# Vectors loaded as tables, x turned first, a last norm turned ahead of its root, and one more early weight load

## The edit

The small vectors are laid side by side in three tables on the way in, so that three DMAs load them. ScalarE's queue issues the identity, then the tables, the rest of the constants and `p`. SyncE's queue issues `x` and then weights at once, without the wait. TensorE turns `x` first, then the tables; `p` is turned inside the first feed-forward. The logarithm for `lru_lambda` moves from the start of the first mixer to the end of the first feed-forward. One more weight block (number 6) is loaded early in each mixture of experts, into a new buffer `SX`; the scratch area for dynamic DMAs is set to 8192 bytes. At the end `XC` times the gain goes to `H` tile by tile as `XC` is written, TensorE turns it without the root, the standard deviations are turned by two one-row matmuls, and the reciprocal is applied per token in the copies out.

```diff
+        SX = sb("SX", [P, SLOT])
...
-        XIN = area(0, 2, D)
-        PIN = area(2048, 4, 256)
+        XIN = area(10240, 2, D)
+        PIN = area(12288, 4, 256)
...
-        OUTT = area(8192, 2, D)
+        OUTT, INVERSE = area(8192, 2, D), area(10240, 2)
...
-        EARLY = [{7: "hot_c", 12: 10240, 13: "h0", 14: "h1", 15: 8192},
-                 {7: 6144, 8: "hot_c", 9: 10240, 10: "xc", 15: 0, 16: 2048, 17: 4096, 19: "h0", 20: "h1"}]
-
-        ISSUED = [(*range(7), 8, 9, 10, 11, 16, 13, 14, 7, 12, 15), ()]
+        EARLY = [{6: "sx", 7: "hot_c", 12: 10240, 13: "h0", 14: "h1", 15: 8192},
+                 {6: "sx", 7: 6144, 8: "hot_c", 9: 10240, 10: "xc", 15: 0, 16: 2048, 17: 4096, 19: "h0", 20: "h1"}]
+
+        ISSUED = [(*range(7), 8, 9, 10, 11, 16, 17, 13, 14, 7, 12, 15), ()]
...
             if place == "hot_c":
                 return (flat(PM[:, 2:4, :]), HIDT)[row]
+            if place == "sx":
+                return SX[:, D * row:D * (row + 1)]
...
                 up(0, after=False)
+                if f == 0:
+                    pe.wait_ge(sig("p_in"), 32)
+                    for l in range(2):
+                        b = fill(f"p{l}", l)
+                        for t in range(2):
+                            for k in range(2):
+                                turn(bank[b][:, (2 * t + k) * P:(2 * t + k + 1) * P], PIN[:, 2 * l + t, k * P:(k + 1) * P],
+                                     full[b] if t == 1 and k == 1 else None)
...
-            pe.wait_ge(cst_in, 16)
-            pe.wait_ge(vec_in, 16 * sum(len(v) for v, _, _ in VEC_GROUPS))
+            pe.wait_ge(sig("ident_in"), 16)
+            pe.wait_ge(x_in, 16)
+            for g in range(2):
+                for t in range(2):
+                    b = fill(f"x{t}{g}", 3 + 2 * t + g, counted=False)
+                    for k in range(4):
+                        turn(bank[b][:, k * P:(k + 1) * P], XIN[:, t, (4 * g + k) * P:(4 * g + k + 1) * P],
+                             full[b] if k == 3 else None)
+            pe.wait_ge(vec_in, 16 * len(VEC_GROUPS))
             for n, (_, _, rows) in enumerate(VEC_GROUPS):
                 fill(f"vec{n}", n)
                 turn(bank[n][:, 0:rows], ROWS_IN[0:rows, n, :], full[n])
-            pe.wait_ge(x_in, 48)
-
-            def turn_tokens(name, b0, src):
-                for t in range(2):
-                    for g in range(2):
-                        b = fill(f"{name}{t}{g}", b0 + 2 * t + g, counted=False)
-                        for k in range(4):
-                            turn(bank[b][:, k * P:(k + 1) * P], src[:, t, (4 * g + k) * P:(4 * g + k + 1) * P],
-                                 full[b] if k == 3 else None)
-
-            for l in range(2):
-                b = fill(f"p{l}", (7, 0)[l])
-                for t in range(2):
-                    for k in range(2):
-                        turn(bank[b][:, (2 * t + k) * P:(2 * t + k + 1) * P], PIN[:, 2 * l + t, k * P:(k + 1) * P],
-                             full[b] if t == 1 and k == 1 else None)
-
-            turn_tokens("x", 3, XIN)
+            pe.wait_ge(cst_in, 16)
...
+                    if g == 0:
+                        emptied(pe, "norm.final")
+                        b = fill("deviations", 7)
+                        for t in range(2):
+                            mm(bank[b][:, t:t + 1], STD[0:1, t * P:(t + 1) * P], ones[0:1, 0:1], t == 0, True,
+                               full[b] if t == 1 else None)
...
+            def set_up():
+
+                step(dve.memset(SC, 0.0))
+                for n, name in enumerate(("c_2", "c_ctx_2")):
+                    ins = dve.tensor_copy(SC[:, :, 30 + n], col[:, COL[name]:COL[name] + 8])
+                ins.then_inc(sig("sc_raw"), 1)
+                for l in range(2):
+                    b = filled(dve, f"p{l}")
+                    dve.tensor_copy(PT(l).rearrange("p k (t n) -> p t k n", t=2),
+                                    bank[b][:, :].rearrange("p (t k n) -> p t k n", t=2, k=2)).then_inc(free[b], 1)
+
             def feed_forward(f, after):
                 scaled_x(f"ffn{f}", after, "ffn_norm", 8 * f)
+                if f == 0:
+                    set_up()
                 if f == 3:
                     modulation_columns()
                 rstd(f"ffn{f}")
...
-            for n, (_, start, rows) in enumerate(VEC_GROUPS):
-                take(f"vec{n}", col[:, start:start + rows], lambda b: b[:, 0:rows])
-
-            step(dve.memset(SC, 0.0))
-            emptied(dve, "vec1")
-            for n, name in enumerate(("c_2", "c_ctx_2")):
-                ins = dve.tensor_copy(SC[:, :, 30 + n], col[:, COL[name]:COL[name] + 8])
-            ins.then_inc(sig("sc_raw"), 1)
-            for l in range(2):
-                b = filled(dve, f"p{l}")
-                dve.tensor_copy(PT(l).rearrange("p k (t n) -> p t k n", t=2),
-                                bank[b][:, :].rearrange("p (t k n) -> p t k n", t=2, k=2)).then_inc(free[b], 1)
-
-            for t in range(2):
-                for g in range(2):
+            for g in range(2):
+                for t in range(2):
                     b = filled(dve, f"x{t}{g}")
                     dve.tensor_copy(XC[:, 4 * g:4 * g + 4, t * P:(t + 1) * P],
                                     halves(b, P)).then_inc(x_ready, 1)
+
+            for n, (_, start, rows) in enumerate(VEC_GROUPS):
+                take(f"vec{n}", col[:, start:start + rows], lambda b: b[:, 0:rows])
+            emptied(dve, "vec2")
 
             def mixer0():
...
+                        if l == 1:
+                            dve.wait_ge(x_ready, X_AT["moe1"] - KT + 1 + k)
+                            ts(H[:, k, 0:S], XC[:, k, 0:S], column("final_norm_2", k), ALU.mult).then_inc(h_ready, 1)
 
                 even()
                 moe(0)
                 odd()
                 moe(1)
-                norm("final", "final_norm_2", 0)
+                b = filled(dve, "deviations")
+                dve.reciprocal(INVERSE, bank[b][:, 0:2]).then_inc(sig("inverse"), 1)
+                dve.wait_ge(sig("inverse"), 1)
                 for g in range(2):
-                    take(f"out0{g}", OUTT[:, 0, g * 512:(g + 1) * 512], lambda b: b[:, :])
+                    b = filled(dve, f"out0{g}")
+                    ts(OUTT[:, 0, g * 512:(g + 1) * 512], bank[b][:, :], INVERSE[:, 0:1], ALU.mult).then_inc(free[b], 1)
 
...
+                if k == 0:
+                    act.wait_ge(sig("sc_raw"), 1)
+                    f(SC[:, :, 30:32], SC[:, :, 30:32], ACT.Silu).then_inc(sig("sc_ready"), 1)
...
+                if k == 0:
+                    step(f(LC[:, 8:12], col[:, COL["lru_lambda"]:COL["lru_lambda"] + 4], ACT.Abs))
+                    step(f(LC[:, 8:12], LC[:, 8:12], ACT.Exp, scale=-1.0))
+                    f(LC[:, 8:12], LC[:, 8:12], ACT.Ln, bias=1.0).then_inc(sig("lam_ln"), 1)
+
+            act.dma_start(cst[:, 0:P], T["const"][:, 0:P]).then_inc(sig("ident_in"), 16)
+            for n, (_, _, rows) in enumerate(VEC_GROUPS):
+                act.dma_start(ROWS_IN[0:rows, n, :], T[f"vec{n}"]).then_inc(vec_in, 16)
+            act.dma_start(cst[:, P:], T["const"][:, P:]).then_inc(cst_in, 16)
+            for l in range(2):
+                act.dma_start(PIN[:, 2 * l:2 * l + 2, :], T["p"][l].rearrange("(t p) f -> p t f", p=P)).then_inc(sig("p_in"), 16)
+
 
             def mixer0():
-                lam = col[:, COL["lru_lambda"]:COL["lru_lambda"] + 4]
-                act.wait_ge(x_ready, X_AT["ffn0"])
-                step(f(LC[:, 8:12], lam, ACT.Abs))
-                step(f(LC[:, 8:12], LC[:, 8:12], ACT.Exp, scale=-1.0))
-                f(LC[:, 8:12], LC[:, 8:12], ACT.Ln, bias=1.0).then_inc(sig("lam_ln"), 1)
                 norm_squares("mix0", "ffn0")
...
-                norm_squares("final", "moe1")
+                for k in range(KT):
+                    act.wait_ge(x_ready, X_AT["moe1"] - KT + 1 + k)
+                    f(SQ[:, k, 0:S], XC[:, k, 0:S], ACT.Square).then_inc(sq_ready, 1)
+                b = filled(act, "norm.final")
+                f(STD[:, 0:S], bank[b][:, 0:S], ACT.Sqrt, bias=const("eps"), scale=1.0 / D).then_inc(free[b], 1)
+                act.wait_ge(sig("inverse"), 1)
                 for g in range(2):
-                    take(f"out1{g}", OUTT[:, 1, g * 512:(g + 1) * 512], view=lambda b: b[:, :])
+                    take(f"out1{g}", OUTT[:, 1, g * 512:(g + 1) * 512], view=lambda b: b[:, :], scale=INVERSE[:, 1:2])
...
             sp.dma_start(XIN, T["x"].rearrange("(t p) f -> p t f", p=P)).then_inc(x_in, 16)
-            for l in range(2):
-                sp.dma_start(PIN[:, 2 * l:2 * l + 2, :], T["p"][l].rearrange("(t p) f -> p t f", p=P)).then_inc(x_in, 16)
...
+                        elif place == "sx":
+                            if l == 1:
+                                filled(sp, "mla.o7")
...
-            sp.wait_ge(vec_in, 16 * sum(len(v) for v, _, _ in VEC_GROUPS))
```

(21 more changed lines are left out.)

## The program it belongs to

```python
def first_block(x, p, ...):
    for layer in range(2):
        x = half_ffn(x, ffn_norm[layer, 0], ffn_w1[layer, 0], ffn_w3[layer, 0], ffn_w2[layer, 0])
        x = x + mixer(rmsnorm(x, mix_norm[layer]), ...)      # gla + rglru, then hgrn2
        x = half_ffn(x, ffn_norm[layer, 1], ffn_w1[layer, 1], ffn_w3[layer, 1], ffn_w2[layer, 1])
        gate = sigmoid(rmsnorm(x, ple_norm[layer]) @ ple_gate[layer])
        x = x + gate * (p[layer] @ ple_proj[layer])
    return rmsnorm(x, final_norm)

def second_block(x, c, ctx, ...):
    for l in range(2):
        h = rms_norm(x, norm_mix[l]) * (1 + sc1) + sh1
        x = x + g1 * (even_layer if l == 0 else odd_layer)(h, hc, ...)
        h2 = rms_norm(x, norm_ffn[l]) * (1 + sc2) + sh2
        x = x + g2 * expert_choice_ffn(h2, moe_router[l], moe_w1[l], moe_w3[l], moe_w2[l])
        ...                                                  # the context likewise, in layer 0
    return rms_norm(x, final_norm)
```

## Baseline

| | |
|---|---|
| median of 3 runs | 2979.53 us (2979.41 to 2980.12) |
| profiled execution, its own time | 2978.64 us |
| its span in the profile | 2976.6 us |
| TensorE busy | 2645.6 us, 89% |
| VectorE, ScalarE busy | 624.6 us, 442.3 us |
| HBM read, mean rate | 695.30 MB, 235 GB/s |
| granted TensorE clock, mean | 0.95 |

### One profiled run, no edit

The page is one execution under the profiler, slowest core; times in us unless marked ns, Lnnn a source line. Parts: engine busy times, 40 slices in busy tenths (PEclk is TensorE's granted clock), DMA queues, the critical chain, the costliest instruction groups (busy, mean ns, idle before and its releaser), DMA issues.

```text
span 2976.6 us, 29886 instructions
## 1 busy us (share of the span) xinstructions
PE 2645.6 (89%) x12427; PEld 1836.9 (62%) x12427; DVE 624.6 (21%) x1321; ACT 442.3 (15%) x763; POOL 44.0 (1%) x55
## 2 busy tenths in 40 slices
PE   7999999999999999999989999888889988665656
PEld 7887678888888878888866563333334755212212
DVE  2011320113102231013133651121113053000002
ACT  1001310013002311003223531000002132000001
POOL 0000000000000001000000200000000000000000
PEclk9999999999999989999999999999999999878777
DMA  8446594445446568444422227999998315999996
GB/s 294 148 154 229 186 306 153 148 139 195 148 150 197 166 230 192 153 147 144 147 72 72 78 106 288 422 422 422 422 422 308 110 47 212 422 421 422 422 422 278
DMA packets 277165, 700.85 MB, mean 235 GB/s; under 512 B 16784, under 2 KB 198968, under 8 KB 229624
## 3 DMA queue, kind: packets, MB, share of 16 engines
q1 hardware_dynamic: 270576, 687.52, 62.7%
q10 hardware_dynamic: 4384, 7.54, 0.8%
q0 software_dynamic: 2112, 4.46, 0.7%
HBM read 695.30 MB, written 4.06 MB: 235 GB/s over the span
## 4 chain that ended last, share of the span: by engine, by line
PE 73%; DMA 19%; DVE 4%; issue 1%; ACT 1%; SPq 1%; ACTq 0%; DVEq 0%
PE bank L520 71%; DMA ring<-moe_w 19%; PE bank L529 2%; SPq L2773 1%; ACT AR L2229 1%; DVE AR L1467 1%; DMA ring<-ada_w 0%; DVE XC L1473 0%; ACT L2229 0%; DVE AR L1479 0%; DVE AR L1470 0%; DVE H L1473 0%; ACTq L2343 0%; DVE AR L1473 0%; DVE H L1470 0%
## 5 line engine op out<-in xcount | busy, mean ns | idle before, releaser
L520 PE MATMUL bank<-H,ring 128*128 128x256 f32 (+1 forms) x5120 | 1148.6, 385 | 21.5 <-DVE H L1470 11.6
L520 PEld LDWEIGHTS bank<-H,ring 128*128 128x128 f32 (+1 forms) x5120 | 968.5, 190 | 189.1 <-issue 48.5
L520 PE MATMUL bank<-ring,AR 128*64 128x512 f32 (+2 forms) x2976 | 582.5, 700 | 214.6 <-DMA ring<-moe_w 203.7
L520 PEld LDWEIGHTS bank<-ring,AR 128*64 128x64 f32 (+2 forms) x2976 | 192.9, 140 | 585.3 <-issue 582.2
L520 PE MATMUL bank<-AR 128*64 128x256 f32 (+14 forms) x1152 | 330.2, 456 | 21.2 <-DVE AR L2156 6.2
L520 PE MATMUL bank<-AR,ring 128*128 128x256 f32 (+2 forms) x1504 | 333.7, 381 | 5.1 <-DVE AR L1479 5.1
L520 PEld LDWEIGHTS bank<-AR,ring 128*128 128x128 f32 (+2 forms) x1504 | 283.9, 189 | 48.0 <-DVE AR L1479 5.6
L2229 ACT ACTIVATE AR<-bank 128x512 f32<-128x512 f32 (+3 forms) x201 | 117.0, 586 | 1241.0 <-PE bank L520 865.2
L520 PEld LDWEIGHTS bank<-AR 128*128 128x128 f32 (+7 forms) x1152 | 179.4, 197 | 130.1 <-issue 96.0
L1467 DVE TENSOR_TENSOR AR<-bank,AR 128x512 f32<-128x512 f32 (+2 forms) x105 | 72.3, 689 | 830.2 <-PE bank L520 790.2
L2229 ACT ACTIVATE AR<-AR 128x512 f32<-128x512 f32 (+5 forms) x154 | 97.1, 653 | 887.2 <-DVE AR L1467 787.4
(11 more groups left out here) (111 smaller groups left out, 567.1 us busy)
## 6 DMA issues: line engine op xcount, KB each, us to landing
ring<-moe_w SPq DMA_DIRECT2D x370, 1024.0 KB, 16.1
ring<-ffn_w SPq DMA_DIRECT2D x132, 1024.0 KB, 5.3
ring<-ada_w SPq DMA_DIRECT2D x48, 1024.0 KB, 5.2
ring<-m_w_in SPq DMA_DIRECT2D x26, 1024.0 KB, 5.5
ring<-even_w_in SPq DMA_DIRECT2D x24, 1024.0 KB, 5.1
AR<-moe_w SPq DMA_DIRECT2D x18, 512.0 KB, 5.8
ring<-m_w_out SPq DMA_DIRECT2D x8, 1024.0 KB, 12.9
ring<-ple_gate SPq DMA_DIRECT2D x8, 1024.0 KB, 5.2
```

Source lines behind the costliest of these rows:

```text
L520: ins = pe.matmul(o, lhsT, rhs, start=start, stop=stop, skip_group_check=True)
```

## Timing with the edit

About level: a run takes 0.36% less time than it did.

The changed kernel takes 2969.4 us (median of 6 runs, 2966.81 to 2971.13), the kernel before 2979.86 us (6 runs, 2979.41 to 2981.26). The ratio is 0.9964, with a 95% interval of 0.9951 to 0.9976: faster by 10.5 us. Timed once more on another chip it took 2966.19 us against 2978.7, ratio 0.996 (0.9946 to 0.9973). The runs of the changed kernel lie within 4 us, those of the kernel before within 2 us in the first series.

A forecast was written before the change was run, and what follows sets the result against it. TensorE was taken to bound the first half and the weight stream both mixtures of experts. Terms of minus 5, 2.7, 5 and 4 us sum to minus 16.7, giving 2962.8, predicted as 2963 us, between 2957.5 and 2970.

The forecast's parts named there:

- The opening: Kernel start: turning begins near 8 us, feed-forward near 14, 6.5 us sooner; turns of p cost 1.7; net minus 5 us.
- The first mixer: Start of first mixer: TensorE's 2.67 us wait for ScalarE's squares goes, as the logarithm chain moves into idle time: minus 2.7 us.
- The mixtures: Both mixtures of experts: one more block there ahead of a stream-bound stage, 2.5 us at 422 GB/s, twice: minus 5 us.
- independent: All places of the change: the terms are independent, since each stage simply starts sooner; their sum is minus 16.7 us.
- The end: Kernel end: VectorE's scaling leaves the path, a table load goes, last copy starts near 2969 instead of 2973.02: minus 4 us.
- The strongest way to the other side: Opening and attention: small loads land as late as 20 us, smaller scratch area slows bias loads: 2988 us; chance 0.03.

## Afterwards

### Why the prediction was right in its direction and range, and wrong in some of its terms

The kernel was forecast at 2963 us, within 2957.5 to 2970, and took 2969.4 on the first chip and 2966.19 on the second: faster, as forecast, but by 10.5 and 12.5 us instead of 16.7. On the first chip it lies inside the range by 0.6 us, and three of its six runs took more than 2970; that it lies inside is in part luck.

What follows is read from the lead: how many us sooner the same TensorE matmul starts than in the trace of the kernel before. Seven traces have the new opening, mixer and end. Two are of the changed kernel, two of it with the extra block taken out of the first mixture, and one each of it with the block issued later there, with the block in neither mixture, and with the block out of the first mixture and the opening's idle time filled.

**The opening** was to bring 5 us: turns from 8 us, weights from 14 us instead of 21, less 1.7 us for the turns of `p`. The turns began at 6.35 us, waited for the vectors until 11.54, and the first matmul on weights started at 14.18 us, 6.8 us sooner. The turns of `p` cost 0.9 us. But the forecast took the group of 32 matmuls at its old 7.14 us, and it took 8.66, since TensorE had stood idle for 1.54 and 1.87 us just before and ran its first six matmuls at half speed; the granted clock was 0.50, that is 1.2 GHz, from 13.8 to 17.2 us. That leaves 6.8 - 1.5 - 0.9 = 4.4 us. In five more traces of this opening 8 to 13 matmuls were slow and 2.5 to 3.9 us were left; with the idle time filled by turns that nobody reads none was slow, 5.3 us were left, and the kernel took 2962.99 us (2961.91 to 2964.64) against 2966.44 (2963.34 to 2968.43) for the same kernel without them. The Trainium skill, TensorE: Matmul & The Clock Gate, Part 1: The HAM clock gate, says that how many matmuls run cold at a kernel's start differs from run to run of one kernel; the traces agree, with 6 and 13 for the same changed kernel.

**The first mixer** was to bring 2.7 us, since ScalarE's logarithm left the path. It brought 2.7 in each of the seven traces.

**The mixtures** were to bring 2.5 us each, for one block of 1.05 MB at 422 GB/s ahead of a stage bound by the stream. This is the step that failed, by half. In the second mixture it held: 2.6 us in each of six traces with the block, and -0.3 us in the one kernel without it. In the first it brought nothing that can be told apart (0.1 to 0.3 us with the block, -0.3 to 0.3 without). The term took the DMA share of 1.01 for the whole stage, but it was read in a window that opens at 1860 us. Ahead of that window, 30 us into the stage, the stream has filled all it may fill and stands still until TensorE frees a slot. That pause was 1.2 us in the kernel before (1844.6 to 1845.8 us) and 3.5 us in the changed one (1840.7 to 1844.2); the time that the extra block had won was waited away there, and the block, used once, gives no room afterwards. In the second mixture no such pause comes after the first free slot.

**What the block also did** the prediction had put at nothing. It called the terms independent, and it feared for GpSimd's bias loads for the smaller scratch area alone. The block, issued at 1679.86 us, shares the DMA engines with four bias loads that GpSimd issues from 1680.93 us. VectorE then waits 1.39 us (1.5 in the other trace of the same kernel) for a load that it never waited for before, nor in any of the five traces of kernels whose first mixture has no such block or has it later. The scratch area is not the cause: with it kept small and the block taken out of the first mixture the four loads landed in 3.2 to 3.9 us, in the kernel before in 3.1 to 4.0, in the changed kernel in 6.3 to 7.2. With the block taken out of the first mixture alone the kernel took 2965.07 us against 2966.19.

The cost of the wait is not one number: in one trace the lead fell by 1.5 us with the wait, a stretch at 1.2 GHz followed, and 4.1 us were gone; in the other the same eight matmuls ran at full speed after the same 2.25 us of idle time, the lead fell by 1.6 us, and 30 us later almost nothing of that was left, since a low stretch of the kernel before did not come. That the wait brings on the low stretch is therefore not shown.

The Trainium skill, DMA: Bandwidth & Descriptors, Queues, rings and completion order, says that each DMA engine takes turns between the queues that have work for it, packet by packet; the trace agrees in part: from 1685.3 to 1688 us packets of both queues run side by side, but none of the bias packets starts before 1685.3 us, 4.3 us after the first of the four loads was issued. In the kernel without the block in the first mixture they start 2.6 us after it, at 1682.3. Why the bias packets start later behind the block is open.

**The end** was to bring 4 us and brought 4.2 to 4.4 in all seven traces. The scaling by VectorE left the path, the first eight turns ran at 2960.38 us beside the root, and one of the two table loads of 1.28 us went.

**The main cause** of the faster time is four pieces of work and waiting taken from the path, which the profiled execution shows at their places: 4.4 us in the opening, 2.7 in the mixer, 2.6 in the second mixture and 4.3 at the end, 14.0 in all. The term of the second mixture is also shown by a run without the block; of the others no run takes a piece out alone, and they are read from the place where the lead rises. The span of the profiled execution is only 8.5 us shorter, since 4.1 us were lost in the attention, with the wait and the low stretch, and 1.4 net elsewhere, nearly all between 350 and 1690 us, where nothing was changed and stretches at 1.2 GHz fell otherwise. Against the forecast of 16.7 us, the span lacks 8.2: 2.5 from the first mixture and 0.6 from the opening, less 0.4 that the second mixture and the end brought beyond their terms, and those 5.5. How much of the median is owed to the wait stays open between 0 and 4 us: taking the block out of the first mixture gave 1.1 us in the medians of five runs on one chip, and the runs of the kernel without it spread from 2963.34 to 2968.43 on another.

The strongest way to the other side was that weights issued right behind `x` would hold back the small loads until 20 us. It did not come: the tables landed at about 11.5 us, 5 us after `x` but 2.4 us sooner than the last of the small vectors before.

### What to carry to other kernels

A block more in store shortens a stage bound by its stream only if the stream never stands still for want of a free slot afterwards; look for a gap in the DMA rates after the stage has begun, not at the mean share. Before a load is moved forward, look at what else is in flight there: here a small load on another queue with a short deadline paid for it. And when a wait is taken from the front of TensorE's work, price the first matmuls behind the gaps that are left at both clock levels, or give the engine something to do in them.

### What was not expected of the hardware

- Two gaps of 1.1 to 2.4 us in a stretch of light work went ahead of 6 to 13 matmuls of over 600 ns each instead of 379; with 16 turns in the gaps, there was none. The slow ones are counted by their duration, as the granted clock can miss them: in one trace it stands at 1.00 from 14.3 to 18.0 us, where the matmuls took 634 ns.
- Through parts of the program that do not differ (300 to 1690 us), the lead over the trace of the kernel before moved by -2.8 to +1.7 us, because stretches at 1.2 GHz came, went or lasted twice as long. A single trace showed each term of a few microseconds at its own place, and for the mixer, the second mixture and the end the traces that had it agree within 0.2 us; the median of five runs shows such a term much less well.
